# Moving the first half of an expert sort ahead of the first unit's rows on VectorE

### What does this kernel compute?

```python
def hier_moe(x, wg, bg, we, be, w1, w3, w2):
    """Top-1 expert group, then top-2 experts within that group; gate = p_group * p_expert."""
    pg = jax.nn.softmax(xf @ wg + bg, axis=-1)
    g_sel = jnp.argmax(pg, axis=-1)
    ...
    top_v, top_i = lax.top_k(le_sel, TOP_K)
    pe = jax.nn.softmax(top_v, axis=-1)
    eid = g_sel[:, None] * EXPERTS_PER_GROUP + top_i
    gates = jnp.sum(one_hot(eid, N_EXPERTS) * (p_top * pe)[..., None], axis=1)
    ...
        h = jax.nn.silu(xt @ w1e) * (xt @ w3e)
        return acc + ge[:, None] * (h @ w2e), None
...
for l in range(DEPTH):
    x = x + mix
    x = x + hier_moe(rmsnorm(x, norm_ffn_g[l]), ...)
```

### Which lines change?

Seven instructions change places in VectorE's program, and one scratch moves:

```diff
-        key, total = krf[:, 940:940 + SORTED], krf[:, 1024:1024 + NE]
+        key, total = krf[:, 1136:1136 + SORTED], krf[:, 1024:1024 + NE]
...
-        pairs_ = vf[:, 0:SORTED * SORTED].rearrange("p (a b) -> p a b", a=SORTED)
+        pairs_ = krf[:, 384:384 + SORTED * SORTED].rearrange("p (a b) -> p a b", a=SORTED)
...
                 freed(dve, l, "tab")
                 dve.sem_inc(tok_ready, 1)
+
+                n = SORTED
+                free(dve.tensor_copy(total, cum[:, 3, :]), "cum")
+                freed(dve, l, "cum")
+                do(STT(key, total[:, FIXED:], float(NE), C("iota")[:, FIXED:NE], ALU.mult, ALU.subtract))
+                do(T(pairs_, bc(key.unsqueeze(1), [128, n, n]), bc(key.unsqueeze(2), [128, n, n]), ALU.is_gt))
+                do(dve.tensor_reduce(order, pairs_, AX, ALU.add))
                 full(dve, l, "tabg")
                 free(dve.tensor_copy(sel[:, 0:FIRST], bank("tabg")[:, 0:FIRST]), "tabg")
+                do(T(pairs_, bc(order.unsqueeze(1), [128, n, n]), bc(C("iota")[:, 0:n].unsqueeze(2), [128, n, n]), ALU.is_equal))
+                do(T(pairs_, pairs_, bc(C("iota")[:, FIXED:NE].unsqueeze(1), [128, n, n]), ALU.mult))
 
                 def sort():
 
-                    n = SORTED
-                    free(dve.tensor_copy(total, cum[:, 3, :]), "cum")
-                    ...
-                    do(T(pairs_, pairs_, bc(C("iota")[:, FIXED:NE].unsqueeze(1), [128, n, n]), ALU.mult))
                     do(dve.tensor_reduce(key, pairs_, AX, ALU.add))
                     dve.tensor_copy(by_place, key).then_inc(order_ready, 1)
```

### What did one profiled run look like?

The page is one execution under the profiler, slowest core; times in us unless marked ns, Lnnn a source line. Parts: engine busy times, 40 slices in busy tenths (PEclk is TensorE's granted clock), DMA queues, the critical chain, the costliest instruction groups (busy, mean ns, idle before and its releaser), DMA issues.

```text
span 837.3 us, 13372 instructions
## 1 busy us (share of the span) xinstructions
PE 736.4 (88%) x5060; PEld 414.7 (50%) x5082; DVE 449.9 (54%) x1075; ACT 155.5 (19%) x313; POOL 116.6 (14%) x169
## 2 busy tenths in 40 slices
PE   7999999999999977665899999999899999767664
PEld 4664554585555533422366545547755555323321
DVE  3397788267244553433355977854742466434226
ACT  3214122311121110010121221142012211101003
POOL 0031020010114221110000300200212152210100
PEclk9999999998999988988899999999989999888888
DMA  9942973867999999999992339348879999999993
GB/s 306 315 166 125 374 183 101 290 250 296 405 415 414 367 411 414 414 420 413 384 375 81 151 116 285 106 120 310 304 293 413 412 355 408 416 419 414 414 401 122
DMA packets 90234, 259.12 MB, mean 309 GB/s; under 512 B 29158, under 2 KB 40826, under 8 KB 74490
## 3 DMA queue, kind: packets, MB, share of 16 engines
q1 hardware_dynamic: 82426, 247.01, 77.4%
q0 software_dynamic: 5952, 8.40, 2.9%
q10 hardware_dynamic: 1792, 2.84, 0.9%
HBM read 261.03 MB, written 13.08 MB: 327 GB/s over the span
## 4 chain that ended last, share of the span: by engine, by line
PE 65%; DMA 19%; DVE 7%; SPq 5%; issue 3%; ACT 1%; DVEq 0%; ACTq 0%
DMA ring<-in_moe_w 18%; PE psum L1205 16%; PE psum L852 13%; PE psum L1232 9%; PE psum L861 7%; PE psum L792 5%; PE psum L1049 4%; PE psum L871 2%; SPq L570 1%; PE psum L1261 1%; PE psum L798 1%; PE psum L1088 1%; DMA ring<-in_w_in 1%; PE psum L927 1%; PE psum L1078 1%
## 5 line engine op out<-in xcount | busy, mean ns | idle before, releaser
L1205 PE MATMUL psum<-ring,arena 128*32 128x256 f32 (+1 forms) x1888 | 187.9, 442 | 53.4 <-DMA ring<-in_moe_w 50.7
L1205 PEld LDWEIGHTS psum<-ring,arena 128*32 128x32 f32 (+1 forms) x1888 | 110.4, 139 | 118.4 <-issue 85.3
L852 PE MATMUL psum<-ring,uT 128*128 128x512 f32 x256 | 113.6, 596 | 0.9 <-DVE uT L1445 0.9
L1232 PE MATMUL psum<-ring,arena 128*32 128x512 f32 (+1 forms) x480 | 88.1, 670 | 20.5 <-DMA ring<-in_moe_w 20.5
L2063 DVE TENSOR_TENSOR x<-x,psum 128x512 f32<-128x512 f32 x64 | 41.1, 683 | 65.4 <-PE psum L1261 58.7
L852 PEld LDWEIGHTS psum<-ring,uT 128*128 128x128 f32 x256 | 47.6, 190 | 55.3 <-issue 54.3
L2008 DVE TENSOR_TENSOR arena<-psum,gff 128x512 f32<-128x512 f32 x48 | 32.6, 687 | 72.3 <-PE psum L792 72.3
L861 PE MATMUL psum<-uT,ring 128*128 128x288 f32 x256 | 63.8, 407 | 0.8 <-DMA ring<-in_w_in 0.8
L1232 PEld LDWEIGHTS psum<-ring,arena 128*32 128x32 f32 (+1 forms) x480 | 26.0, 134 | 68.8 <-issue 67.5
L1049 PE MATMUL psum<-ring,mixT 128*128 128x512 f32 x128 | 58.9, 612 | 0.0
L1532 DVE SCALAR_TENSOR_TENSOR cb<-glp,prm,cb 128x256 f32<-128x256 f32 x120 | 55.8, 534 | 0.6 <-DVE hst L1684 0.4
(11 more groups left out here) (382 smaller groups left out, 874.8 us busy)
## 6 DMA issues: line engine op xcount, KB each, us to landing
ring<-in_moe_w SPq DMA_DIRECT2D x178, 1024.0 KB, 14.9
ring<-in_w_in SPq DMA_DIRECT2D x24, 1024.0 KB, 12.9
ring<-in_w_out SPq DMA_DIRECT2D x8, 1024.0 KB, 8.1
y_scratch<-in_w_out SPq DMA_DIRECT2D x1, 2304.0 KB, 17.9
arena<-in_state_ret SPq DMA_DIRECT2D x16, 128.0 KB, 5.4
out<-arena SPq DMA_DIRECT2D x16, 128.0 KB, 2.6
xn_scratch<-rows ACTq DMA_DIRECT2D x4, 512.0 KB, 4.6
mixT<-in_moe_w SPq DMA_DIRECT2D x2, 1024.0 KB, 5.0
```

The source lines that it names most:

```text
L852: i = pe.matmul(b, uTk[:, k, 128 * t:128 * t + 128], w[:, k, :], start=k == 0, stop=k == KT - 1)
L1205: i = pe.matmul(b[64 * j + n * d:64 * j + n * d + n, 0:FE], xsT[:, u // 2, k, s:s + n], weight13(q, j, k), start=k == 0, stop=k == KT - 1, ...
L1232: i = pe.matmul(b[64 * h + n * d:64 * h + n * d + n, :], hT[:, h, f, n * d:n * d + n], weight2(q, f, j), start=f == 0, stop=f == 1, skip_g ...
```

### How long did it take before?

| | |
|---|---|
| median of 3 runs | 836.58 us (835.5 to 838.28) |
| the profiled execution | 839.26 us, of which its span is 837.3 us |
| PE busy | 736.4 us (88%) |
| VectorE busy | 449.9 us (54%) |
| ScalarE, GpSimd busy | 155.5 us (19%), 116.6 us (14%) |
| DMA | 259.12 MB, mean 309 GB/s |

### What did the forecast say?

PE's matmuls and waits for weights, with the DMA engines full, take turns as limit. Wait and clock terms give 4.63 us in layer 1 and 4.43 in layer 2, 9.1 together: median 836.58 to 827.5, range 824.8 to 834.8.

### What happened to the run time?

New time over old: 0.9941, so faster.

The changed kernel took 831.73 us (median of 4 runs, 830.88 to 832.33), the kernel before in the same session 836.35 (835.5 to 838.28): a ratio of 0.9941 with a 95% interval of 0.9921 to 0.9961, so 4.6 us less by the medians and 3.3 to 6.6 by the interval. That is inside the range and about half of the 9.1 forecast. The profiled execution took 832.18 us with a span of 830.4 (before: 839.26 and 837.3); PE was busy 731.4 us (736.4), VectorE 449.8 (449.9).

The account below looks back on a forecast made before the run.

Parts of the forecast that it names:

- The six instructions fit into VectorE's idle time: Ahead of `tokens(0, 0)`: 3.60 us of work fit into 3.92 and 3.72 us of idle; 0.3 us per layer allowed for overrun.
- The gates' copy: On VectorE ahead of `tokens(0, 0)`: slips from 180.79 to about 181.3, costed at nothing.
- The scratch in `kr`: VectorE's sort: same shapes and engine, only the address differs, so the old durations were taken.
- PE's wait goes whole: Ahead of `up(2)`: `hidden(0)` comes 3.60 us earlier and frees the bank in time, saving 1.49 and 1.48 us.
- The clock stays: From PE's transposes through `up(2)`: clock stays at 1.00, saving 0.64 + 2.50 us in layer 1, 0.35 + 2.60 in layer 2.
- Rival A: Around `up(2)`: the clock falls all the same, only the wait's 2.97 us goes, 833.6; one layer falling 830.7; chance 0.19.
- term of 2.50 + 0.64 in layer 1: Clock gain: 2.50 us in `up(2)`, 0.64 us from the start of L792 x2 up to it.
- the condition: If the timed runs of before already kept their clock in a layer: 5.9 us less, time 830.7.
- The sum passes to the weights' stream whole: SP's issue behind `up(2)` comes earlier, DMA gaps close, so weights come earlier by all 4.63 and 4.43 us, 9.1 together.
- the partial gap: DMA engines from 275.5 to 281.5, share 0.77: to give the other 0.5 us of layer 1's gain, out of 1.4.
- rival B: DMA engines after `up(2)`: the weights' stream takes the gain back, 836.6, no change; chance 0.12.
- rival C: GpSimd's first gather, held up by comparisons beside it, lands up to 4.0 us late; slower, 840.6; chance 0.09.

### Why the prediction came out as it did

*The six instructions fit into VectorE's idle time.* Right, with 0.23 and 0.28 us left in layers 1 and 2 (0.32 and 0.12 forecast), and four of them would have been enough. The gates' copy slipped to 182.38 - 180.05 = 2.33 us behind the start of L1886; forecast was about 181.3 - 179.07 = 2.2. It cost nothing.

*The scratch in `kr`.* Right in the durations (0.75 to 0.76 us). Its timed runs alone are the one result here without an explanation.

*PE's wait goes whole.* Right: no idle ahead of L792 x2.

*The clock stays.* Right for the changed kernel, in 6 of 6 layer passes, and larger than forecast: 4.94 and 4.93 at the end of `up(2)` against 4.63 and 4.43. From the start of L792 x2 to `up(2)` it took 196.00 - 194.35 = 1.65, where 1.87 was estimated; and in layer 2 `up(2)` had taken 6.39 before, where the prediction took the length of its stretch, 6.20, for it. The rule of the Trainium skill that was set against it ("TensorE: Matmul & The Clock Gate", Part 4, on transposes), as the prediction read it, would have had the clock fall behind ten transposes and twelve short matmuls. The trace says no here: the clock is 1.00 from 196.00 and from 602.40. Rival A is refuted for the changed kernel.

*The clock before.* This is the step that failed first. The term of 2.50 + 0.64 in layer 1 was read from one execution and taken from the median, as if each execution of the kernel before fell in both layers. Three of five did not in layer 1. The prediction saw the condition ("the same reasoning holds if the timed runs of before already kept their clock in a layer"), priced it at 830.7 for one layer, and had a hint: the profiled execution stood 2.7 us above the median, and a fall in layer 1 is worth 217.97 - 214.94 = 3.03 at the last group (means of two and of three executions). What one execution has over the median can't be taken from the median too. In the mean over the five executions this is 217.97 - 216.15 = 1.8 us of the miss. These five come from several sessions and at least two chips; how often the timed runs of the result's session fell in layer 1 no trace shows.

On why one wait costs the clock and the next does not, the rows show only that it happens, with the wait at 1.48 in both layers of one execution. The Trainium skill, "TensorE: Matmul & The Clock Gate", Part 1, section "What's actually happening", says that the gate judges activity on a grid of time that runs free of the kernel, so that it depends on where in it the work lands. The traces agree in so far as the same program falls in some executions and not in others; that the grid is the cause, no run here shows.

*The sum passes to the weights' stream whole.* This is the second step that failed. In layer 1 the executions of before that fell reach the last group at 217.97, the changed kernel at 214.74: 3.2 us, where 4.63 was forecast; 1.4 went on the way. PE at `up(9)` already waited for weights in the kernel before, and the prediction read no row there. PE's timeline of the kernel before:

```profile
246.71 3.67 PE L1205 MATMUL psum<-ring,arena 128*64 128x256 f32 x32 [0.76 <-issue]
```

SP's issues for that half unit in the changed kernel:

```profile
221.82 0.35 SPq L575 DMA_DIRECT2D ring<-in_moe_w  x1
222.28 0.54 SPq L576 DMA_DIRECT2D ring<-in_moe_w  x1
```

From issue to landing (from the view of transfers, the two together):

```profile
ring<-in_moe_w SPq DMA_DIRECT2D x2, 1024.0 KB, 21.1
```

PE came sooner and waited 2.57 instead of 0.76, and in two of the four executions that waited over 2 us here (after three times, and the four moved) the clock fell behind it: `up(9)` took 5.26 and 6.39. In the partial gap, 85 to 100 us after `tokens(0, 0)`, the stretch of the changed kernel in layer 1 is

```profile
269.22:284.22 15.00, 14.94 (x115) 7.91 (x114) 8.23 (x17) 2.58 (x6) 5.55 (x8) 1.00 0.90 335
```

against a DMA share of 0.93 in all five executions of the kernel before (0.88 and 0.89 in the other two of the changed kernel): the gap that should have given 0.5 grew by 15 x 0.03 = 0.45 or more. That is rival B in part: the stream takes back some of what it got. It is not all of it: with the wait at `up(9)` removed, layer 1 still started its last group within 0.6 of the changed kernel. The engines then moved 403 GB/s over the 214 us, against 400: hardly more. What keeps layer 1 from going under 214 us in all those executions is not settled by these runs. In layer 2 the step held: the three executions that fell in full start the last group at 217.40 in the mean, after at 212.76, 4.64 against the 4.43 forecast; with the two later falls the mean is 4.10.

So of the 9.06 forecast, 5.5 arrived at the last group: layer 1 lost 4.63 - 1.41 = 3.22 (1.82 for falls that weren't there, 1.40 in the stream), layer 2 0.33. Another 0.9 went between the last group and the end of the last L1232 (4.6 in the table); where, these runs do not show.

*The gather of the first rows* (rival C). Refuted. GpSimd's timeline in the changed kernel:

```profile
179.15 1.20 POOL L2471 DMA_INDIRECT rows<-xn_scratch,sg  x1 [56.65 <-DVE sg L1864]
180.66 1.00 POOL L2471 DMA_INDIRECT rows<-xn_scratch,sg  x1 [0.31 <-issue]
182.67 0.69 POOL L2476 COPY sg<-sg 128x1 f32<-128x1 f32 x2 [1.02 <-DVE sg L1897]
```

From issue to landing the first took, in the view of transfers,

```profile
rows<-xn_scratch,sg POOLq DMA_INDIRECT x1, 4.2
```

against 4.3, and the second instruction took 1.00 beside VectorE's comparison at 180.80, as it did without.

### What carries over to other kernels?

A wait of PE that is followed by a slow clock is worth more than its length, but only in the executions where the clock falls: take several profiles before such a term goes into a median, and be warned when the profiled execution lies above it. Moving work into another engine's idle time costs nothing while the idle time holds it, and the shortest way to the gain is to free what PE waits for (four of the six would have done). An earlier PE is worth only the idle time of the DMA engines that it removes: read their share over the whole stage, which was 0.98 in the layers that gained 3 to 4.6 us, and 1.00 before as after in those that gained next to nothing. Read PE's small waits for data further on too: the 0.76 us ahead of `up(9)` became 2.57, and twice in four executions such a wait cost a fall of the clock.

### What did the hardware show that was not expected?

- One program with the same wait of 1.48 us had a clock of 1.00 behind it in layer 1 and 0.60 in layer 2 of one execution; over eight executions with the wait the fall came in 3 of 8 first layers and 8 of 8 second ones.
- GpSimd's small copy took 0.69 us for two, beside VectorE's L1898 from 182.46 to 183.21, where it took 0.30 alone. It took 0.69 in both layers of all three executions of the changed kernel, and 0.30 again in the run with four moved, where no such instruction stands beside it. The Trainium skill, "SBUF — State Buffer", section "Who interferes with whom", has a VectorE instruction with two SBUF inputs block a GpSimd one that reads SBUF, and the trace agrees: the first of the two copies took 0.58 and ended just behind L1898, the second took its 0.17. The gather's instruction, beside L1894, did not grow. Neither was on the path.
- In ten layer passes the ten transposes and twelve short matmuls ran without a wait between them, and the clock stayed through `up(2)` in all ten; there it fell only in passes with PE idle ahead of L792 x2, in 11 of 16.
